# Identity products on TensorE while it waits for the norms

### What does this kernel compute?

```
def rms_norm(x, g):
    xf = x.astype(jnp.float32)
    y = xf * lax.rsqrt(jnp.mean(xf * xf, axis=-1, keepdims=True) + EPS)
    return (y * g.astype(jnp.float32)).astype(x.dtype)

    for layer in range(DEPTH):
        hn = rms_norm(h, norm_mix[layer])
...
            h = h + even_mixer(hn, ...)
            h = h + swiglu(rms_norm(h, norm_ffn[layer]), ...)
...
            h = h + odd_mixer(hn, ...)
            h = h + moe_swiglu(rms_norm(h, norm_ffn[layer]), ...)
    return rms_norm(h, norm_final)
...
    for l in range(DEPTH):                       # second block
        h = rms_norm_2(x, ffn1_pre_g[l])
        x = x + FFN_RESID * rms_norm_2(swiglu_2(h, ...), ffn1_post_g[l])
        h = rms_norm_2(x, mix_pre_g[l])
        x = x + rms_norm_2(hybrid_mix(h, ...), mix_post_g[l])
        h = rms_norm_2(x, ffn2_pre_g[l])
        x = x + FFN_RESID * rms_norm_2(swiglu_2(h, ...), ffn2_post_g[l])
```

### What was edited?

Between its last matmul and the turn of a norm, TensorE multiplies the identity with itself, in fp32, into a bank that nobody reads at that time: ten products at once, five when the first tile of `H` is there, four when its sum of squares is there. After the experts, where two norms follow each other, the fives and fours come twice and the ten are left out. At the start of the kernel eleven products stand before the first turn, and eight behind the transposes of the router's logits.

```
-            def turn_norm():
+            def keep_busy(bank, n):
+                for _ in range(n):
+                    mm(BANK[bank][:, 0:P], IDENT[:, :], IDENT[:, :], start=True, stop=True)
+
+            def turn_norm(after_experts=False):
+
+                bank = 1 if after_experts else 3
+                if not after_experts:
+                    keep_busy(bank, 10)
+                for _ in range(2 if after_experts else 1):
+                    pe.wait_ge(s["h_ready"], nxt("h_ready", 2) - 1)
+                    keep_busy(bank, 5)
+                    pe.wait_ge(s["ssq_ready"], nxt("ssq_ready", 2) - 1)
+                    keep_busy(bank, 4)
+                turn_tiles()
+
+            def turn_tiles():
 
                 for t in range(TT):
                     pe.wait_ge(s["diag_ready"], nxt("diag_ready"))
...
                 last.then_inc(s["score_ready"], 1)
+                keep_busy(7, 8)
 
                 pe.wait_ge(s["msk_ready"], 1)
...
             pe.wait_ge(s["first_ready"], 1)
-            turn_norm()
+            keep_busy(3, 11)
+            nxt("ssq_ready", 2)
+            turn_tiles()
             even_mixer(EV_PROJ, EV_OUT)
...
-                turn_norm()
+                if l == 0:
+                    turn_norm(after_experts=True)
+                else:
+                    turn_norm()
                 ffn(f1)
```

### What does the profiler show before the change?

How to read it: one execution, slowest core, us unless ns; L and a number is a source line. 1 busy time by engine, 2 the same in 40 slices (tenths; PEclk the granted TensorE clock), 3 DMA queues, 4 the chain that set the end, 5 groups by cost and what they waited for, 6 DMA issues and landing times.

```text
span 2684.0 us, 40623 instructions
## 1 busy us (share of the span) xinstructions
PE 2557.8 (95%) x15258; PEld 2245.9 (84%) x15258; DVE 1917.2 (71%) x2597; ACT 1466.3 (55%) x1870; POOL 63.8 (2%) x137
## 2 busy tenths in 40 slices
PE   8999999899999999999999899889899899898998
PEld 8689987688888888888888799788899899787997
DVE  5555565689898889889998755687655555687554
ACT  4543354577777777777777544522544444523433
POOL 7000000000000000000000000000000000000000
PEclk9899999899999999999999899888999999889999
DMA  7255543499999999999999755422555556313553
GB/s 196 79 166 186 175 129 130 148 364 362 350 352 363 359 350 357 370 349 353 364 360 361 236 184 186 133 63 75 180 183 184 159 184 183 108 56 103 180 183 99
DMA packets 481892, 597.22 MB, mean 223 GB/s; under 512 B 21882, under 2 KB 313154, under 8 KB 481760
## 3 DMA queue, kind: packets, MB, share of 16 engines
q1 hardware_dynamic: 478048, 589.47, 65.1%
q0 software_dynamic: 3712, 6.00, 0.8%
HBM read 594.35 MB, written 1.05 MB: 222 GB/s over the span
## 4 chain that ended last, share of the span: by engine, by line
PE 89%; DVE 8%; ACT 2%; issue 1%; DMA 0%; SPq 0%; DVEq 0%; ACTq 0%
PE bank L602 24%; PE bank L764 23%; PE bank L790 11%; PE bank L614 11%; PE bank L586 5%; PE bank L583 2%; PE bank L820 2%; PE bank L1327 1%; DVE arena L2636 1%; PE bank L775 1%; PE bank L885 1%; DVE wlo_ring L1937 1%; PE bank L1059 1%; PE bank L1143 1%; PE bank L711 1%
## 5 line engine op out<-in xcount | busy, mean ns | idle before, releaser
L1937 DVE TENSOR_TENSOR wlo_ring<-raw_ring,whi_ring 128x1024 fp32r<-128x1024 f32 (+1 forms) x1122 | 1319.3, 1220 | 135.3 <-ACT whi_ring L1374 127.0
L1374 ACT CAST whi_ring<-raw_ring 128x1024 fp32r<-128x1024 f32 (+1 forms) x1122 | 1140.8, 1053 | 206.2 <-DMA raw_ring<-in_od_exp_w_dram 150.9
L602 PE MATMUL bank<-xhi,whi_ring 128*128 128x256 f32 x1760 | 498.8, 283 | 0.4 <-DVE xlo L1994 0.4
L602 PE MATMUL bank<-xhi,wlo_ring 128*128 128x256 f32 x1760 | 498.0, 283 | 0.0
L602 PE MATMUL bank<-xlo,whi_ring 128*128 128x256 f32 x1760 | 497.9, 283 | 0.0
L602 PEld LDWEIGHTS bank<-xhi,whi_ring 128*128 128x128 f32 x1760 | 337.3, 192 | 4.8 <-issue 0.9
L602 PEld LDWEIGHTS bank<-xlo,whi_ring 128*128 128x128 f32 x1760 | 337.4, 192 | 3.9
L602 PEld LDWEIGHTS bank<-xhi,wlo_ring 128*128 128x128 f32 x1760 | 337.3, 192 | 0.0
L2012 DVE TENSOR_TENSOR hid<-sil,bank 128x256 f32<-128x256 f32 x110 | 46.4, 421 | 402.2 <-ACT sil L1425 402.2
L1425 ACT ACTIVATE sil<-bank 128x256 f32<-128x256 f32 x110 | 42.3, 385 | 499.1 <-PE bank L602 499.1
L764 PE MATMUL bank<-whi_ring,xg0hi 128*128 128x512 f32 x448 | 180.3, 402 | 0.8 <-issue 0.8
(11 more groups left out here) (503 smaller groups left out, 3823.7 us busy)
## 6 DMA issues: line engine op xcount, KB each, us to landing
raw_ring<-in_od_exp_w_dram SPq DMA_DIRECT2D x672, 512.0 KB, 5.4
raw_ring<-in_ffn_w_gate_dram SPq DMA_DIRECT2D x88, 512.0 KB, 3.9
raw_ring<-in_ffn_w_up_dram SPq DMA_DIRECT2D x88, 512.0 KB, 5.5
raw_ring<-in_ffn_w_down_dram SPq DMA_DIRECT2D x88, 512.0 KB, 5.3
raw_ring<-in_ev_ffn_w_dram SPq DMA_DIRECT2D x66, 512.0 KB, 5.1
raw_ring<-in_w_in_dram SPq DMA_DIRECT2D x42, 512.0 KB, 4.0
raw_ring<-in_od_w_in_dram SPq DMA_DIRECT2D x24, 512.0 KB, 4.1
raw_ring<-in_ev_w_in_dram SPq DMA_DIRECT2D x20, 512.0 KB, 5.2
```

Of the source, the lines that this page charges most:

```text
L602: last = mm(BANK[qb][:, half * S:half * S + n], w[:, kt, :], x, start=(kt == 0 and a == 0), stop=(kt == KT - 1 and a == 2))
L1374: nc.scalar.copy(WHI[:, slot, 0:n], RAW[:, slot, 0:n]).then_inc(s["hi_ready"], 1)
L1937: V_.tensor_tensor(WLO[:, slot, 0:n], RAW[:, slot, 0:n], WHI[:, slot, 0:n].bitcast(F32), ALU.subtract)\
```

### How long did it take before?

| what | before |
|---|---|
| median of 3 runs | 2684.25 us (2683.16 to 2690.68) |
| the profiled execution | 2685.76 us, span 2684.0 us |
| mean granted clock of TensorE | 0.969 |
| TensorE matmul busy | 2557.8 us (95%) |
| TensorE weight load busy | 2245.9 us (84%) |
| VectorE busy | 1917.2 us (71%) |
| ScalarE busy | 1466.3 us (55%) |
| HBM read | 594.35 MB |

### What was expected?

TensorE was taken to set the pace (95% busy), added products helping only by holding the granted clock. Terms 14.4, 0.9, 2.5 and 0.5 us sum to 18.3 us off 2684.25, thus 2666 us, range 2658 to 2675.

### Faster or slower?

The kernel needs nearly the same time, 0.3% less.

The change makes the kernel faster by 0.3%, less than half of what was forecast: 2676.76 us (median of 16 runs) against 2684.71 us (16 runs of the kernel before), ratio 0.997, 95% interval 0.9959 to 0.998. That is 8.0 us where 18.3 us had been forecast, and 2676.76 us lies above the range.

The account below looks back on a forecast made before the run.

Parts of the forecast that it names:

- the six long norms: After five post-norms and the experts: turn starts on time, ends 2.6 us earlier; net 2.4 us x 6 = 14.4 us.
- the start: Kernel start: eleven products before the first turn of 6.67 us, after 4.89 us idle, win 2.5 us.
- behind the router: Behind the router's logits, where idle time follows anyway: products win 0.5 us.
- the plain norms: Three plain residuals: nineteen products overrun 2.61 us idle by about 1.6 us; turn ends at best 0.3 us earlier, 0.9 in all.
- The strongest way to the other side: Clock falls in gaps anyway: nineteen products take 8 us, nine turns start up to 1 to 5 late; about 2700; slower 0.04.

### Why the forecast had the direction right and the size wrong

The forecast was: 14.4 us from the six long norms (five post-norms and the one after the experts, where TensorE waits over 7 us), 0.9 us from the three plain ones of the first block (where it waits 2.61 us), 2.5 us at the start and 0.5 us behind the router, 18.3 us in all, and 2666 us. Measured are 8.0 us and 2676.76 us.

**The main cause of the gain is the granted clock in the turns behind long waits.** Before, TensorE stood idle for 7.35 us at a post-norm, the clock fell to 1.2 GHz, and the turn took 6.18 us; with the products it is 2.4 GHz and 3.84 us there. The six long norms together went from 82.3 to 70.8 us. With products at the five post-norms and after the experts alone the kernel took 2675.16 us against 2684.90 us, ratio 0.9965 (0.9955 to 0.9976), which is all of the gain. With eight columns instead of 128 in every product, equally many of them, the clock was low again (0.60 in the mean of the last turn, which took 6.17 us), and the kernel took 2696.68 us. The Trainium skill's page "TensorE: Matmul & The Clock Gate" says in its section "What's actually happening" that "the default state is throttled, and activity releases the throttle"; the traces agree (0.50 in the turn after the idle stretch, 1.00 with the products). In the run with eight columns, though, the clock was 0.50 over a stretch of 2.00 us in which the matmul row was busy for 2.00 us.

**The step that failed first: the plain norms were forecast from one row.** The forecast took the turn of 5.47 us at a clock of 0.60 (the third of them) for all three, and set what a faster turn would give back against the late start behind nineteen products at all three. The other two took 3.84 us already, so there was nothing to give back. The late start itself came out near its forecast (1.6 us; about 4 us of products in a wait of 2.61 us makes 1.4 us, and 1.5 us was measured). The three norms went from 21.6 to 24.0 us: a loss of 2.4 us instead of a gain of 0.9 us. With the first ten products left out there, the three took 19.9 us in the trace. The kernel took 2674.19 us, ratio 0.9967 (0.9954 to 0.998) where the change has 0.997, so the times do not tell the two apart.

**The long norms: right in kind, too large.** Forecast were 14.4 us, and the traces show 11.5 us (82.3 to 70.8 us). Half of the 6.18 us, rounded up, had been put at 3.5 us; a turn at full clock takes 3.84 us, a number that stood in the trace of before, at the plain norms. That makes 13.53 - 11.38 = 2.15 us at a post-norm where the clock holds, not 2.4 us. In two of five it did not hold: the clock was 0.83 in the mean of the turn at 1712 us, and that norm took 12.10 us, with the same gap of 1.9 us between its products as in the three where it held. What decides between them is not shown. The forecast said that the gaps are under 2 us, which is so behind the post-norms (1.89 us; after the experts one is 2.72 us), and took the clock to survive them each time, which is not so. After the experts the norm went from 14.10 to 12.65 us, 1.5 us instead of 2.4 us, with its turn at 3.84 us.

**The start: near its size on its stretch, no gain seen in the time.** Forecast 2.5 us, measured 2.0 us up to the first projection. The profile gives a clock of 1.00 for the first turn of the kernel before, though its 32 passes took 6.67 us, so at the start the lengths are the evidence and not the clock. With the products at the start alone the kernel took 2684.03 us against 2684.50 us, ratio 1.0001: there, 1.6 us were lost again in the next norm, whose turn ran in part at 1.2 GHz (5.47 us, clock 0.69 in the mean). This is shown in one trace; that it is so on average is not.

**Left out of the sum: the rest of the kernel does not keep its length.** The forecast put every stage between the norms at no change, without a reason. The FFNs keep their length (187.3 to 187.4 us in every trace). The four mixers took 605.7 us before and 609.1 us after, 3.4 us given back. In the second of them the clock is low for longer after the change: 0.69 in the mean of 361 to 372 us, where it was 0.84 before. In the traces of the change and of the five other kernels the four mixers took 596.6 to 609.1 us, in no order by where the products stand: 605.5 us with products at the post-norms alone, 596.6 us at the plain norms alone, 603.1 us with nine instead of nineteen at the plain ones, 603.4 us with eight columns, 606.0 us at the start alone. So the products are not seen to bring the 3.4 us on, and one pair of traces can't say how much of it is chance. That part stays open: by the stages of the norms and the start the change should win 2.0 + 11.5 - 2.4 = 11.1 us, and the medians over 16 runs give 8.0 us, with an interval of 5.4 to 11.0 us.

**Behind the router** 0.5 us was forecast; router and experts took 1.2 us less after the change. In three other kernels without products there this stage took 1012.0 to 1012.8 us, and in two with them 1012.6 and 1015.5 us, so that 1.2 us is within its own scatter and no effect is shown.

The strongest way to the other side, products at half clock that push the turns back, is what the eight-column products brought about (2696.68 us; the last turn began 8.00 us after the last matmul). With 128 columns the turns behind the five post-norms began 7.34 to 7.36 us after it, as before.

### What carries over to other kernels?

Work that only holds the clock belongs where the clock falls without it and where the wait is longer than the work: behind 7.35 us of wait the norm became 2.15 us shorter where the clock held, while 4.4 us of products in a wait of 2.61 us made the norm 1.36 us longer where the turn had been at full clock already. Read the granted clock at every repetition of a stage before one row is multiplied by their number; two of three turns here had nothing to gain. And look at the clock that the filler itself gets, and let it end before the awaited value: behind products with eight columns the last turn ran at 0.60 in the mean and took 6.17 us, and nine with 128 columns ended 0.32 us before the diagonal of a plain norm and cost nothing there (6.65 us with and without them).

### What did the runs show that had not been expected?

- The products with eight columns did not hold the clock: it was 0.50 over a stretch of 2.00 us in which both matmuls and weight loads were busy for 2.00 us. The kernel before shows the like at its start, where TensorE runs 128x8 matmuls one after the other from 14.0 us on: they come every 0.11 us at first and every 0.21 us from 17 us on. Busy time by stretch there, with the granted clock third from the end:

```profile
14.00:17.00 3.00, 3.00 (x30) 3.00 (x29) 3.00 (x8) 3.00 (x6) 3.00 (x7) 1.00 0.66 154
17.00:21.50 4.50, 4.50 (x23) 4.50 (x23) 2.79 (x3) 1.23 (x2) 4.33 (x11) 0.50 0.71 180
```

- The same code with the same 2.61 us of idle time before it takes 3.84 or 5.47 us, by where the low stretch of the clock falls. One mixer, the second, took 125.3, 126.9 (three times) or 128.5 us (three times) in seven traces, steps of 1.6 us, and no order of the products goes with it.
- Single executions of one kernel spread by 10 us and more here (2677.6 to 2692.01 us for the kernel before), and the spread goes with the granted clock: of 29 other executions of that kernel the five fastest, 2677.3 to 2679.3 us, had a mean clock of 0.974 or 0.975, and the four slowest, 2690.2 to 2692.4 us, had 0.966.
